# First mixer of a two-layer encoder: x loaded in two-block transfers, first two weight units interleaved, zero-padded score queries

## The edit

- x comes as blocks 0 and 1 alone and then as three transfers of two blocks; its layout in HBM puts two blocks side by side. The halves of units 0 and 1 are loaded between them.
- Units 0 and 1 are both multiplied block by block as x comes, in eighths by turns, instead of one after the other.
- x's window, the rest of the parameters and the gate's second matrix are loaded behind units 11 and 8 instead of behind unit 5. The window comes in two transfers.
- The queries of the stick-breaking heads (`qbT`) get a tile of their own for each head of a pair, in which the other head's 64 rows are zero. The score matmuls contract over 128 rows instead of 64; their columns stay the same. The zeros are written once, by GpSimd.
- The square roots and reciprocals for the token-wise factor (`rinv_col`) are one instruction each for the first norm instead of four, with a semaphore of their own.
- `SEQ0` has a new order: `root` and `rinv` come ahead of unit 3's matmuls and of `hi5`; many `hi`, `lo`, `cp`, `turn`, `oh` and `ol` steps stand elsewhere.

```diff
 SEQ0 = """
-hh0 sq0 hl0 hi0 hh1 lo0 hh2 sq1 hl1 u0:0-8 hh3 hl2 sq2 hl3 hh4 add1 hh5 hl4 hh6 sq3 hl5 hh7 hl6 hl7 hi1 add2 lo1
-sq4 hi2 add3 u1:0-8 lo2 sq5 hi3 add4 hi4 lo3 u2:0-8 sq6 add5 hi5 add6 sq7 lo4 add7 lo5 ssq hi6 lo6 u3:0-8 root
-rinv u4:0-8 hi7 ae0 ae1 lo7 be4.0 z0 be4.1 be4.2 be4 hi8 gt u5:0-2 gtc sig0 lo8 gz u5:2-3 gabs z1 left0 u5:3-6
-turn0 u5:6-8 cp0 glog u6:0-4 sig1 ae5 gs u6:4-8 gexp ae6 left1 z2 hi9 gd sig2 gkd lo9 hi10 turn1 z3 gdec lo10
-left2 cp1 u7:0-3 sig3 turn2 u7:3-8 left3 u8:0-8 hi11 lo11 u9:0-8 hi12 lo12 u10:0-8 hi13 lo13 be10.0 be10.1
...
+hf0 hh0 hl0 lf0 u0:0-1 hh1 sq0 hl1 hf1 lf1 u1:0-1 u0:1-2 u1:1-2 sq1 add1 hh2 hh3 hl2 hl3 u0:2-3 u1:2-3 u1:3-4 u0:3-4
+hi0 lo0 sq2 add2 hh4 hl4 hh5 hl5 hi1 lo1 u0:4-5 u1:4-5 u0:5-6 sq3 add3 sq4 hh6 hh7 hl6 hl7 u0:6-7 u1:5-6 u0:7-8
+u1:6-7 u1:7-8 add4 hi2 lo2 add5 u2:0-8 sq5 sq6 add6 hi3 sq7 hi4 lo3 add7 ssq root rinv u3:0-8 lo4 u4:0-8 be4.0 hi5
+lo5 lo6 ae0 hi6 hi7 ae1 lo7 z0 be4.1 be4.2 be4 hi8 gt u5:0-2 sig0 gtc lo8 gz gabs z1 u5:2-3 left0 turn0 u5:3-6 u5:6-8
+cp0 glog u6:0-4 sig1 ae5 gs u6:4-8 gexp ae6 left1 z2 gd sig2 gkd lo9 hi9 turn1 z3 gdec hi10 lo10 left2 u7:0-3 sig3
+u7:3-8 left3 u8:0-8 hi11 hi12 u9:0-8 cp1 turn2 hi13 lo11 u10:0-8 be10.0 be10.1 u11:0-5 be10.2 be10 hi14 pv0 lo12 lo13
...
-        qbT = s0("qbT", [P, SH // 2, WIN0])
+        qbT = s0("qbT", [P, SH // 2, 2, WIN0])
...
-            for c in range(KC):
-                sp.dma_start(xv[:, c, :], xT[c]).then_inc(x_loaded[c], 16)
-                if c == 0:
-
-                    sp.dma_start(w_raw[0][:, 0:T], unit_src(0)[:, 0:T]).then_inc(first_loaded, 16)
-                    sp.dma_start(w_raw[0][:, T:UC], unit_src(0)[:, T:UC]).then_inc(w_loaded[0], 16)
-            for u in range(1, FIRST):
+            x_block(0, 1)
+            sp.dma_start(w_raw[0][:, 0:T], unit_src(0)[:, 0:T]).then_inc(first_loaded[0], 16)
+            x_block(1, 1)
+            sp.dma_start(w_raw[1][:, 0:T], unit_src(1)[:, 0:T]).then_inc(first_loaded[1], 16)
+            x_block(2, 2)
+            sp.dma_start(w_raw[0][:, T:UC], unit_src(0)[:, T:UC]).then_inc(w_loaded[0], 16)
+            x_block(4, 2)
+            sp.dma_start(w_raw[1][:, T:UC], unit_src(1)[:, T:UC]).then_inc(w_loaded[1], 16)
+            x_block(6, 2)
+            for u in range(2, U_END):
                 unit(u)
-            sp.dma_start(x[:, :, :], xT[:, :, Q0:T].rearrange("c p t -> p c t")).then_inc(win_loaded, 16)
-            sp.dma_start(par[:, S_GLA:S_END], small[:, S_GLA:S_END]).then_inc(rest_loaded, 16)
-            sp.dma_start(wg2_sb[:, :], wg2).then_inc(wg2_loaded, 16)
-            for u in range(FIRST, U_END):
-                unit(u)
+                if u == RAW0 - 1:
+                    sp.dma_start(wg2_sb[:, :], wg2).then_inc(wg2_loaded, 16)
+                elif u == RAW0 + 2:
+                    sp.dma_start(par[:, S_GLA:S_END], small[:, S_GLA:S_END]).then_inc(rest_loaded, 16)
+                    for k in range(2):
+                        sp.dma_start(x[:, k:KC:2, :], xT[:, :, k, Q0:T].rearrange("c p t -> p c t")).then_inc(win_loaded, 16)
...
+            for hh in range(2):
+                step(g.memset(qbT[SD * (1 - hh):SD * (1 - hh) + SD, :, hh, :], 0.0))
...
+                if norm == 0:
+                    s.activation(root_col[:, 0:TT], ps[:, B_SSQ - 1, 0:TT], ACT.Sqrt, scale=1.0 / D,
+                                 bias=eps_col[:, 0:1]).then_inc(root_col_done, 1)
...
+                if norm == 0:
+                    dve.wait_ge(root_col_done, 1)
+                    v.reciprocal(rinv_col[:, :], root_col[:, :]).then_inc(rinv_col_ready, 1)
...
+                    elif n == "qb":
+                        for hh in range(2):
+                            rows = slice(SD * hh, SD * hh + SD)
+                            ins = v.scalar_tensor_tensor(qbT[rows, part, hh, :], src[rows, 0:WIN0], SD ** -0.5, rinv[rows, Q0:T],
+                                                         ALU.mult, ALU.mult)
...
                 elif name == "z":
-                    j, rows = i // 2, slice(SD * (i % 2), SD * (i % 2) + SD)
+                    j, hh = i // 2, i % 2
                     pe.wait_ge(a_taken, taken(("qb", j), ("kb", j)))
...
-                    mm(zs[:, 0:ZB], qbT[rows, j, QA:WIN0], kbT[rows, j, :], start=True, stop=True)
-                    mm(zs[:, ZB:ZN], qbT[rows, j, 0:P], kbT[rows, j, 0:ZA], start=True, stop=True).then_inc(sb_z, 1)
+                    mm(zs[:, 0:ZB], qbT[:, j, hh, QA:WIN0], kbT[:, j, :], start=True, stop=True)
+                    mm(zs[:, ZB:ZN], qbT[:, j, hh, 0:P], kbT[:, j, 0:ZA], start=True, stop=True).then_inc(sb_z, 1)
```

More of the change, by code:

```diff
@@ L83 @@
 RAWX = 11
-FIRST = 6
 U_X = N0 + RAW0
@@ L104 @@
[L104 to L108, removed]
@@ L109 @@
-u22:6-8 sig7 left6 u23:0-6 hi26 ae22 turn6 lo25 silu0 u23:6-8 left7 u24:0-6 cp6 hi27 gow0 turn7 ae23 goh0 lo26
-u24:6-8 cp7 hi28 gol0 pv3 ae24 lo27 silu1 gow1 lo28 goh1 oh3 gol1 ol3
+hf0 hh0 hl0 lf0 u0:0-1 hh1 sq0 hl1 hf1 lf1 u1:0-1 u0:1-2 u1:1-2 sq1 add1 hh2 hh3 hl2 hl3 u0:2-3 u1:2-3 u1:3-4 u0:3-4
+hi0 lo0 sq2 add2 hh4 hl4 hh5 hl5 hi1 lo1 u0:4-5 u1:4-5 u0:5-6 sq3 add3 sq4 hh6 hh7 hl6 hl7 u0:6-7 u1:5-6 u0:7-8
+u1:6-7 u1:7-8 add4 hi2 lo2 add5 u2:0-8 sq5 sq6 add6 hi3 sq7 hi4 lo3 add7 ssq root rinv u3:0-8 lo4 u4:0-8 be4.0 hi5
@@ new lines @@
+lo5 lo6 ae0 hi6 hi7 ae1 lo7 z0 be4.1 be4.2 be4 hi8 gt u5:0-2 sig0 gtc lo8 gz gabs z1 u5:2-3 left0 turn0 u5:3-6 u5:6-8
+cp0 glog u6:0-4 sig1 ae5 gs u6:4-8 gexp ae6 left1 z2 gd sig2 gkd lo9 hi9 turn1 z3 gdec hi10 lo10 left2 u7:0-3 sig3
+u7:3-8 left3 u8:0-8 hi11 hi12 u9:0-8 cp1 turn2 hi13 lo11 u10:0-8 be10.0 be10.1 u11:0-5 be10.2 be10 hi14 pv0 lo12 lo13
+lo14 u11:5-8 cp2 turn3 ae11 hi15 u12:0-3 cp3 lo15 oh0 ol0 pv1 u12:3-8 oh1 u13:0-8 hi16 u14:0-8 hi17 u15:0-8 hi18 lo16
+ol1 lo17 be15.0 be15.1 be15.2 be15 u16:0-4 hi19 gkv0 lo18 u16:4-8 gst0 lo19 u17:0-2 hi20 ae16 u17:2-8 gkv1 lo20
@@ L111 @@
+u18:0-3 ae17 hi21 z4 lo21 gst1 u18:3-8 sig4 hi22 z5 u19:0-1 ae18 left4 lo22 u19:1-8 sig5 u20:0-1 ae19 go0 left5 turn4
+goc0 gsq0 lo23 gnm0 u20:1-2 cp4 hi23 gn0 gln0 u20:2-7 turn5 cp5 go1 pv2 goc1 gsq1 gn1 oh2 u20:7-8 gln1 u21:0-3 ae20
+ol2 z6 u21:3-8 sig6 u22:0-6 hi24 hi25 u22:6-8 z7 sig7 left6 ae21 gnm1 hi26 ae22 turn6 u23:0-6 lo24 silu0 u23:6-8
+left7 u24:0-6 cp6 hi27 ae23 gow0 turn7 lo25 lo26 u24:6-8 cp7 goh0 hi28 pv3 ae24 gol0 lo27 silu1 gow1 lo28 goh1 oh3
+gol1 ol3
 """.split()
@@ L342, in trunk @@
         unit_done = sem("unit_done")
-        first_loaded = sem("first_loaded")
+        first_loaded = [sem(f"first_loaded{u}") for u in range(2)]
         first_hi = sem("first_hi")
         first_lo = sem("first_lo")
-        x_loaded = [sem(f"x_loaded{c}") for c in range(KC)]
+        x_loaded = {c: sem(f"x_loaded{c}") for c in (0, 1, 2, 4, 6)}
         win_loaded = sem("win_loaded")
@@ L359, in trunk @@
         ssq_done = sem("ssq_done")
+        root_col_done = sem("root_col_done")
+        rinv_col_ready = sem("rinv_col_ready")
         root_done = sem("root_done")
@@ L458, in trunk @@
         out_written = sem("out_written")
-        N_CONSTS = 18
+        N_CONSTS = 20
         WARM_UP = 12
@@ L564, in unit, with x_block @@
                 sp.dma_start(w_raw[raw_slot(u)][:, 0:cols], unit_src(u)).then_inc(w_loaded[raw_slot(u)], 16)
-            for c in range(KC):
-                sp.dma_start(xv[:, c, :], xT[c]).then_inc(x_loaded[c], 16)
-                if c == 0:
-                    sp.dma_start(w_raw[0][:, 0:T], unit_src(0)[:, 0:T]).then_inc(first_loaded, 16)
-                    sp.dma_start(w_raw[0][:, T:UC], unit_src(0)[:, T:UC]).then_inc(w_loaded[0], 16)
-            for u in range(1, FIRST):
-                unit(u)
-            sp.dma_start(x[:, :, :], xT[:, :, Q0:T].rearrange("c p t -> p c t")).then_inc(win_loaded, 16)
-            sp.dma_start(par[:, S_GLA:S_END], small[:, S_GLA:S_END]).then_inc(rest_loaded, 16)
-            sp.dma_start(wg2_sb[:, :], wg2).then_inc(wg2_loaded, 16)
-            for u in range(FIRST, U_END):
-                unit(u)
+            def x_block(c, many):
+                sp.dma_start(xv[:, c:c + many, :], xT[c // 2, :, c % 2:c % 2 + many, :]).then_inc(x_loaded[c], 16)
+            x_block(0, 1)
[8 more added lines that the diff above has]
+            for u in range(2, U_END):
+                unit(u)
+                if u == RAW0 - 1:
[4 more added lines that the diff above has]
+                        sp.dma_start(x[:, k:KC:2, :], xT[:, :, k, Q0:T].rearrange("c p t -> p c t")).then_inc(win_loaded, 16)
             for n in range(2):
@@ L637, in hi @@
                 cols = down0_cols(u)
[L638 to L642, removed]
+                if u < 2:
+                    act.wait_ge(w_loaded[u], 16)
+                    s.activation(w_hi[u][:, T:UC], w_raw[u][:, T:UC], ACT.Copy).then_inc(w_hi_ready, 1)
                     return
@@ L668, in roots @@
                 act.wait_ge(ssq_done, norm + 1)
-                for n, (_, many) in enumerate(NORM_COLS[norm]):
```

(65 more changed lines are left out.)

## The program it belongs to

```python
def rms_norm(x, g):
    return x * lax.rsqrt(jnp.mean(x * x, axis=-1, keepdims=True) + EPS) * g

def mixer_gla_sb(h, w_in, w_gate2, b_gate, gla_norm, w_out):      # h = rms_norm(x, norm_mix[0])
    qa, ka, va, ra, ga, qb, kb, vb = split_cols(h @ w_in, AB_SPLITS)
    log_a = log_sigmoid(ga @ w_gate2 + b_gate) / GLA_TAU
    o_a = gla_chunk_causal(qa * (GLA_DK ** -0.5), ka, va, log_a)
    o_a = o_a * lax.rsqrt(jnp.mean(o_a * o_a, -1, keepdims=True) + EPS) * gla_norm * silu(ra)
    o_b = stick_breaking(qb, kb, vb)
    return concatenate([o_a, o_b]) @ w_out

def stick_breaking(q, k, v):                                      # 8 heads of 64
    z = einsum('bhqd,bkhd->bhqk', q, k) * 64 ** -0.5
    log_1m = where(mask, log_sigmoid(-z), 0)
    suffix = cumsum(log_1m, reverse=True) - log_1m
    w = where(mask, exp(log_sigmoid(z) + suffix), 0)
    return einsum('bhqk,bkhd->bqhd', w, v)
```

## The kernel as it stood

| | before |
|---|---|
| time, median of 3 runs | 507.29 us (505.52 to 509.82) |
| the profiled execution | 510.06 us |
| its span, slowest core (core 2) | 508.3 us |
| spans of the 8 cores | 497.5 to 508.3 us |
| mean granted clock, cores 0 to 7 | 0.966 0.969 0.954 0.960 0.963 0.977 0.969 0.966 |
| TensorE busy | 475.6 us (94%) |
| VectorE, ScalarE busy | 347.3 us (68%), 323.3 us (64%) |
| loads of x: eight blocks | 256 KB each, 8.0 us from issue to landing |
| load of x's window, load of the rest of the parameters | 776 KB, 183 KB; issued behind unit 5 |

### Profiler output for the unedited kernel

The page is one execution under the profiler, slowest core; times in us unless marked ns, Lnnn a source line. Parts: engine busy times, 40 slices in busy tenths (PEclk is TensorE's granted clock), DMA queues, the critical chain, the costliest instruction groups (busy, mean ns, idle before and its releaser), DMA issues.

```text
span 508.3 us, 7666 instructions; the slowest of 8 cores (497.5 to 508.3 us)
## 1 busy us (share of the span) xinstructions
PE 475.6 (94%) x2847; PEld 384.5 (76%) x2847; DVE 347.3 (68%) x617; ACT 323.3 (64%) x539; POOL 16.7 (3%) x38
## 2 busy tenths in 40 slices
PE   6979999999989896999999999999998799999994
PEld 5864778888768796989999999999777455555431
DVE  3854381212672885899999998877796479988312
ACT  5846761523267871878888887656686599887322
POOL 3002030000010100000000000000000000000000
PEclk7996859999999999799999999999998899999998
DMA  7994022322330169999855565799997384899950
GB/s 205 307 320 158 1 83 62 105 84 84 88 99 23 43 177 324 324 307 347 289 169 163 147 173 163 220 323 334 316 328 241 116 270 144 273 318 340 335 183 21
DMA packets 31143, 101.73 MB, mean 200 GB/s; under 512 B 3505, under 2 KB 4674, under 8 KB 31106
## 3 DMA queue, kind: packets, MB, share of 16 engines
q1 hardware_dynamic: 30738, 100.37, 62.1%
q10 hardware_dynamic: 368, 0.87, 0.6%
HBM read 100.96 MB, written 0.26 MB: 199 GB/s over the span
## 4 chain that ended last, share of the span: by engine, by line
PE 76%; DVE 11%; ACT 5%; SPq 3%; issue 3%; DMA 2%; DVEq 0%; ACTq 0%
PE ps L1286 21%; PE ps L1279 10%; PE ps L1288 10%; PE ps L1280 10%; PE ps L1281 10%; PE ps L1666 4%; DVE w_lo L949 3%; PE ps L1521 3%; DMA w_raw<-w_mix 2%; ACT w_hi L650 2%; DVE sbA L1017 2%; PE ps L1362 2%; SPq L576 1%; PE ps L1363 1%; DVE rinv L965 1%
## 5 line engine op out<-in xcount | busy, mean ns | idle before, releaser
L949 DVE TENSOR_TENSOR w_lo<-w_raw,w_hi 128x1024 fp32r<-128x1024 f32 (+2 forms) x161 | 181.2, 1152 | 70.1 <-ACT w_hi L650 69.9
L650 ACT ACTIVATE w_hi<-w_raw 128x1024 fp32r<-128x1024 f32 (+2 forms) x161 | 156.5, 997 | 58.1 <-PE ps L1281 45.8
L1286 PE MATMUL ps<-h_parts,w_hi 128*128 128x388 f32 x336 | 98.7, 364 | 1.2 <-DVE us L1106 1.2
L1288 PE MATMUL ps<-h_parts,w_lo 128*128 128x194 f32 x336 | 85.2, 254 | 0.0
L1286 PEld LDWEIGHTS ps<-h_parts,w_hi 128*128 128x128 f32 x336 | 63.4, 189 | 1.8 <-DVE us L1106 1.4
L1288 PEld LDWEIGHTS ps<-h_parts,w_lo 128*128 128x128 f32 x336 | 64.3, 191 | 0.0
L1286 PE MATMUL ps<-y,w_hi 128*128 128x384 f32 x176 | 50.5, 361 | 0.0
L1288 PE MATMUL ps<-y,w_lo 128*128 128x192 f32 x176 | 44.0, 250 | 0.0
L1279 PE MATMUL ps<-h_hi,w_hi 128*128 128x194 f32 (+1 forms) x112 | 38.7, 345 | 4.2 <-DVE w_lo L945 2.1
L1279 PE MATMUL ps<-w_hi,h_parts 128*66 128x512 f32 (+1 forms) x102 | 42.4, 416 | 0.0
L1280 PE MATMUL ps<-w_lo,h_parts 128*66 128x512 f32 (+1 forms) x102 | 39.2, 384 | 0.0
(11 more groups left out here) (244 smaller groups left out, 788.0 us busy)
## 6 DMA issues: line engine op xcount, KB each, us to landing
w_raw<-w_up SPq DMA_DIRECT2D x88, 512.0 KB, 8.5
w_raw<-w_mix SPq DMA_DIRECT2D x52, 512.0 KB, 8.0
w_raw<-w_down SPq DMA_DIRECT2D x22, 512.0 KB, 9.2
w_raw<-w_down SPq DMA_DIRECT2D x16, 384.0 KB, 3.7
w_raw<-w_down SPq DMA_DIRECT2D x16, 320.0 KB, 3.0
xv<-xT SPq DMA_DIRECT2D x8, 256.0 KB, 8.0
x<-xT SPq DMA_DIRECT2D x1, 776.0 KB, 16.8
bias_sb<-bias ACTq DMA_DIRECT2D x1, 576.0 KB, 9.7
```

The source lines that it names most:

```text
L650: s.activation(w_hi[split_slot(u)][:, 0:cols], w_raw[raw_slot(u)][:, 0:cols], ACT.Copy).then_inc(w_hi_ready, 1)
L949: v.tensor_tensor(w_lo[split_slot(u)][:, 0:cols], w_raw[raw_slot(u)][:, 0:cols], w_hi[split_slot(u)][:, 0:cols].bitcast(F32), ALU.subtract ...
L1286: mm(ps[:, bank, 0:2 * n], w[0], hi_lo.rearrange("p a t -> p (a t)"), start=first, stop=False, skip_group_check=True)
L1288: return mm(ps[:, bank, 0:n], w[1], hi_lo[:, 0, :], start=False, stop=last, skip_group_check=True)
```

## On the chip

Faster: a run takes 2.5% less time than it did.

| | before | changed |
|---|---|---|
| time, median (lowest to highest) | 506.4 us of 4 runs (503.19 to 509.82) | 493.42 us of 4 runs (492.83 to 495.64) |
| ratio, 95% interval | | 0.9752 [0.9704, 0.98] |
| spans of the 8 cores in the profiled execution | 497.5 to 508.3 us | 487.1 to 490.5 us |
| mean granted clock, lowest and highest core | 0.954, 0.977 | 0.979, 0.989 |
| first score matmul, earliest and latest core | 35.45, 38.52 us | 35.01, 38.20 us |

A forecast was written before the change was run, and what follows sets the result against it. TensorE was taken to bound the first mixer, through its wait and its clock. First scores 6 us earlier and 6 us of clock gave 507 - 12 = 495 us, with a range of 489 to 502 us.

The forecast's parts named there:

- The rival: First mixer, 64-row scores again: order and earlier roots keep the clock at 1.00, 493.4 us within 1.5; no chance given.
- first scores near 32.5: Start of the first mixer: first score matmuls begin near 32.5 instead of 38.5 us, 6 us earlier.
- Units 0 and 1 side by side: Start, while x arrives: both units end near 18.7 instead of 20.7 us, since x sets their pace; 2 us.
- The wait of 3 us ahead of the scores: TensorE before the first scores: roots no longer wait for the late weight unit, so the 3 us go.
- The last 1 us: Ahead of the first scores: a remainder of about 1 us of TensorE's idle time between units goes too.
- The 12 us given for units 2 to 4: Ahead of the first scores: units 2 to 4 need the same 12 us as before.
- The reason given for the wait: ScalarE stood 5.38 us for a weight unit landing at 30.1, behind x's window and parameters; square roots queued behind it.
- the clock's share: First mixer, three slow stretches on core 2 cost 11.5 us; 6 us counted as gain, part turning into waits.
- The gain lasts: Behind the first mixer: nothing waits for loads, so the gain of 12 us stays to the end.

## Review

### Why the prediction was right in sum, and wrong in how it was made up

The change took the kernel from 506.4 to 493.4 us. 495 us had been forecast, with 489 to 502 as the range: 6 us by an earlier start of the first scores and 6 us by TensorE's clock.

**The main cause is TensorE's clock, as forecast, and most of what it cost hangs on the rows of the score matmuls.** Before, at the scores of the first four heads TensorE ran at its lower level (granted clock 0.50) in one to three stretches per core, while the profile showed it busy nearly all the time. That cost 3.4 to 12.0 us per core, 7.5 on average and most on the core that sets the time. After the change it cost nothing on any core. With everything changed but the score matmuls over 64 rows again, the clock fell again on all eight cores (3.4 to 8.5 us, 6.6 on average) and the kernel took 501.9 us. That is 9.2 us more than the kernel beside it, which had 128 rows and was otherwise the full change but for the place of some small loads. The rival, that the new order and the missing wait ahead of the scores are enough to keep the clock up, fell with this run: there both were in place.

**Waits have a part of their own.** With the zero-padded queries put into the old kernel alone, it took 502.9 us, 4.6 us less than before, and the clock still cost 1.4 to 5.1 us on four of the eight cores. With the new start and full rows but the old order, it cost 3.4 to 5.1 us on four cores, most of it right among waits of TensorE (135 to 144 us). And before the change the slowest core's clock fell half a microsecond ahead of the first score matmul, within 3.12 us of idle TensorE, so those rows can't have caused that fall. The cost of nothing took both: full rows and an order with few waits. That the waits bring these falls about is read from the traces and was not tried alone.

The Trainium skill, in "TensorE: Matmul & The Clock Gate", section "Part 1: The HAM clock gate (the "warmup" mystery)", says that the gate sets the clock by how busy TensorE has been recently. The falls among waits agree with that. The others agree only if busy is not what the profile's busy column counts: that column read 4.00 of 4.00 us at a granted clock of 0.50 and of 1.00 alike, and the rows used made the difference.

Why the padding is free: its zeros add no columns. At full clock two 512-column score matmuls took 1.12 us over 64 rows and 1.12 us over 128, and the weight load took 186 and 190 ns. The same page, section "LDWEIGHTS (loading the stationary operand)", says that this load depends on its columns and not on the contraction rows; the trace agrees.

**Step that failed: "first scores near 32.5".** They came at 35.2 us on the core that had been slowest (forecast: 6 us earlier; measured: 3.3), and 0.9 us earlier on the average of the eight cores. The 6 us were three terms. Units 0 and 1 side by side were to end 2 us earlier, at 18.7 us: they ended near 19.8, 1 us earlier. The wait of 3 us ahead of the scores was to go: it did, from 3.12 us to 0.21. The last 1 us, idle time between units, did not go but grew by 0.6 us: the reciprocal (3.35 us on VectorE), moved ahead of unit 4's low part, made TensorE wait 0.87 us for that low part, a new wait out of the very step that removed the old one. The reciprocal was forecast to end near 28.5 us and ended at 30.6. The 12 us given for units 2 to 4 are their own matmuls and leave out those of the squared sums between them: the stretch had taken 14.7 us (20.7 to 35.4), and with the reciprocal out of the way it is what the first scores wait for.

The wait was also read from a core where it was largest: on four of the eight cores it had been only 0.7 to 1.4 us. With the whole old start kept and the rest changed, the first scores came only 0.1 us later on average than with the new start. The reason given for the wait, a late weight unit behind the small loads, was only in part what mattered: once the roots stand ahead of that unit in ScalarE's order, the loads don't matter. With the small loads put back to their old place the kernel took 492.7 us, no more than with them moved.

**Step that was too low: the clock's share.** Half of its 11.5 us was expected to turn into waits, since ScalarE is nearly always busy from 60 to 70 us. With the old order some of it did: with the padding alone, 1.4 to 2.3 us on the cores whose clock stayed up. With the new order nothing did, because **the new order of the evictions, gates and transposes was worth more than forecast**, which had given it no term at all: with the old order put back from the first scores on, everything else changed, the kernel took 499.5 us, 6.8 us more. On cores whose clock never fell, the way from the first scores to the output projection took 5.6 us longer (131.8 us instead of 126.2), of which 4.6 us were read as waits: transposes waiting 2.5 us for the gates' product instead of 0.2, the linear attention's state 1.6 us instead of 0.3.

One chain of kernels from old to new, each as a ratio to the old kernel run beside it: 0.990 with the padding, 0.980 with the new order behind the first scores too, 0.974 with the new start as well. That is about 5, 5 and 3 us. The 95% intervals of these ratios reach more than half a per cent (2.5 us) to either side, so these shares are rough; the last was also measured side by side, 495.7 us against 492.7. Taken away from the finished kernel, the padding is worth 9 us and the order 7, more than their shares in the chain: each of the two loses part of its worth without the other, as the falls of the clock that remain with the old order show.

**"The gain lasts" held.** From the output projection on, the changed kernel took 325.6 to 327.4 us, against 326.8 to 328.5: nothing was given back, and a microsecond more was gained, probably by two waits in layer 1's attention: one of 0.6 to 0.8 us on its queries, which went when their token-wise reciprocal got a semaphore of its own, and one of 2.1 us, which became 1.7. That was not tried alone. The forecast missed it.

That the sum came out near 495 was in part luck. On the slowest core a start term too large by 3 us met a clock term too small by 6 and an order term of 3 that was left out, and that core gained 19.6 us, not 12. But the terms were read from it alone and taken off the median, which gained 13.0: it went from 508.3 to 488.7 us, and another core, at 490.5, became the slowest, late to its scores after its clock had stood at the lower level for 10.2 us of the start, against 3.4 us on this one.

### What to carry to other kernels

A matmul that contracts over part of the rows costs no more time of its own than a full one, but here a few of them near each other and near other small matmuls brought TensorE's clock down for 3 to 10 us, full matmuls included. Where the clock column falls while the busy column is full, look at the rows, and pad with zeros; then look at the waits nearby, since with the padding alone the clock still cost up to 5.1 us. When a stretch differs from core to core, take its terms on several cores: here the wait ahead of the first scores was 3.1 us on the slowest core and 0.7 us on another. And when a wait is removed, count everything that then stands in its place on each engine's queue, small matmuls too: the next bound was only 3 us behind.

### What the runs showed of the hardware

With 64-row score matmuls in the otherwise changed kernel, the granted clock fell to 0.50 at the second head's scores or just behind them on five cores (41.7 to 44.0 us), behind eight matmuls of 17 rows and without any idle TensorE since the first scores. On all eight it fell between 55.6 and 59.4 us, around sixteen matmuls of 2 columns and the transposes and scores after them, 2 to 4 us behind an idle 0.82 us. With 128 rows, 64 of them zeros in the queries, and nothing else changed, none of these stretches fell on any core, though the idle 0.82 us stayed. The zeros counted like data: half of each padded tile is zero. Score matmuls over 64 rows of the later heads (130 to 168 us) never brought the clock down before.

Full rows were no guarantee. With 128 rows the clock still fell on one core at 36.8 us after 2.64 us of idle TensorE, and with the old order on four of eight cores, mostly between 135 and 144 us among waits of 0.7 to 1.6 us.

Cores that run the same program fell at different places (43 to 49 us on one, 57 to 64 us on another). Of the 10.8 us by which they ended apart before, 3.1 us arose ahead of the first scores and 7.7 us between them and the output projection, where the clock cost 12.0 us on the slowest core and 3.4 on the fastest. In the changed kernel, without the falls, that way took 126.2 us on all eight.
